# Weight blocks of 1 MB loaded in two transfers of half their columns

**Trace summary.** The page is one execution under the profiler, slowest core; times in us unless marked ns, Lnnn a source line. Parts: engine busy times, 40 slices in busy tenths (PEclk is TensorE's granted clock), DMA queues, the critical chain, the costliest instruction groups (busy, mean ns, idle before and its releaser), DMA issues.

```text
span 254.1 us, 3419 instructions; the slowest of 8 cores (250.7 to 254.1 us)
## 1 busy us (share of the span) xinstructions
PE 217.6 (86%) x1502; PEld 134.0 (53%) x1502; DVE 49.7 (20%) x107; ACT 53.2 (21%) x87; POOL 13.9 (5%) x28
## 2 busy tenths in 40 slices
PE   0479999999999999999998969889999966766672
PEld 0454443446566446666885647556666444434341
DVE  0183320557413110601011021120000200000002
ACT  2089100864410335010110310011101010003002
POOL 8300070001000000000000000000000000000000
PEclk9999999999999999999999979999999999999998
DMA  7999999999999999999999999999999999999911
GB/s 145 251 313 339 331 346 334 335 346 333 333 342 323 332 342 338 320 348 333 339 348 328 342 337 324 334 334 339 337 339 331 337 339 347 315 348 344 297 76 41
DMA packets 12343, 79.78 MB, mean 314 GB/s; under 512 B 1503, under 2 KB 1787, under 8 KB 3368
## 3 DMA queue, kind: packets, MB, share of 16 engines
q1 hardware_dynamic: 11832, 78.79, 93.1%
q0 software_dynamic: 352, 0.63, 1.0%
q10 hardware_dynamic: 144, 0.13, 0.3%
HBM read 79.29 MB, written 0.26 MB: 313 GB/s over the span
## 4 chain that ended last, share of the span: by engine, by line
PE 62%; DMA 30%; ACT 2%; DVE 2%; issue 1%; SPq 0%; DVEq 0%; ACTq 0%
PE acc L668 27%; DMA raw<-wstream 25%; PE acc L729 11%; PE acc L832 6%; PE acc L784 5%; DMA xt<-x_t 5%; PE acc L857 3%; PE acc L771 1%; PE acc L752 1%; PE acc L681 1%; PE acc L722 1%; PE acc L809 1%; PE acc L945 1%; PE acc L826 1%; DVE xt L478 1%
## 5 line engine op out<-in xcount | busy, mean ns | idle before, releaser
L668 PE MATMUL acc<-raw,hw 128*64 128x256 f32 x320 | 35.9, 381 | 1.7 <-DMA raw<-wstream 1.6
L668 PE MATMUL acc<-raw,xn_own 128*64 128x256 f32 x288 | 33.9, 383 | 0.0
L668 PEld LDWEIGHTS acc<-raw,hw 128*64 128x64 f32 x320 | 22.4, 137 | 14.6 <-DMA raw<-wstream 2.8
L729 PE MATMUL acc<-xt,raw 128*128 128x512 f32 x64 | 28.2, 595 | 0.0
L668 PE MATMUL acc<-raw,act_t 128*64 128x256 f32 x160 | 19.5, 385 | 9.6 <-DMA raw<-wstream 9.6
L668 PEld LDWEIGHTS acc<-raw,xn_own 128*64 128x64 f32 x288 | 19.6, 137 | 11.4 <-issue 1.7
L668 PEld LDWEIGHTS acc<-raw,act_t 128*64 128x64 f32 x160 | 11.2, 136 | 17.6 <-DMA raw<-wstream 10.1
L729 PEld LDWEIGHTS acc<-xt,raw 128*128 128x128 f32 x64 | 12.0, 190 | 15.2 <-issue 14.3
L707 PE MATMUL acc<-ident,xt 128*128 128x128 f32 x32 | 5.5, 345 | 11.0 <-DMA ident<-ident_d 9.7
L784 PE MATMUL acc<-raw,xt 128*128 128x512 f32 x32 | 14.3, 594 | 0.0
L832 PE MATMUL acc<-sc_scaled,xr 128*128 128x256 f32 x64 | 14.1, 381 | 0.0
(11 more groups left out here) (201 smaller groups left out, 196.6 us busy)
## 6 DMA issues: line engine op xcount, KB each, us to landing
raw<-wstream SPq DMA_DIRECT2D x70, 1024.0 KB, 25.2
xt<-x_t SPq DMA_DIRECT2D x4, 512.0 KB, 8.5
raw<-kstream SPq DMA_DIRECT2D x4, 512.0 KB, 16.5
raw<-wstream SPq DMA_DIRECT2D x1, 512.0 KB, 31.3
raw<-wstream SPq DMA_DIRECT2D x2, 256.0 KB, 28.3
swt<-sgu_wt POOLq DMA_DIRECT2D x1, 256.0 KB, 11.8
mask_f<-score_mask POOLq DMA_DIRECT2D x1, 128.0 KB, 10.4
out<-y ACTq DMA_DIRECT2D x1, 128.0 KB, 2.6
```

Source lines behind the costliest of these rows:

```text
L668: mm = pe.matmul(dst[h * T:(h + 1) * T, :], lhs(k), w[:, k, h * DV:(h + 1) * DV], start=(first and k == 0), stop=(last and k == 3), skip_g ...
L729: mm = pe.matmul(bank[B_K[hd]], w[:, k, :], xt[:, k, :], start=(k == 0), stop=(k == KD - 1))
```

**Timings so far.**

| | before |
|---|---|
| time, median of 3 runs | 256.39 us (255.67 to 256.6) |
| the profiled execution's own time | 256.0 us |
| its span on the slowest core (core 7) | 254.1 us |
| spans of the 8 cores | 250.7 to 254.1 us |
| PE (matmul) busy | 217.6 us, 86% |
| DVE / ACT / POOL busy | 49.7 / 53.2 / 13.9 us |
| DMA moved | 79.78 MB in 12343 packets, mean 314 GB/s |
| SyncE's queue (q1) | 11832 packets, 78.79 MB, 93.1% of 16 engines' span |
| share of the chain of waits | PE 62%, DMA 30% |

**Task.**

```python
xn = rms_norm(h, norm1_w)
u, v, q, k, vg, r, g_lr, gate_a, gate_b = split(xn @ w_in + b_in)
ya = chunked_sgu(gelu(u), gelu(v), ...)                       # gMLP branch
yb = gla(q, k, vg, log_sigmoid(g_lr @ w_gk2 + b_gk) / 16, r, gla_norm_w)
h += (sigmoid(gate_a) * (ya @ w_a) + sigmoid(gate_b) * (yb @ w_b)) @ w_out
xn2 = rms_norm(h, norm2_w)
h += (silu(xn2 @ w_gate) * (xn2 @ w_up)) @ w_down             # width 2816
out = rms_norm(h, final_norm_w)
```

**Change tried.** Each block of `wstream` but the last one is loaded by two transfers, columns 0 to 1023 and columns 1024 to 2047, one after the other on SyncE's queue. Both count on the slot's semaphore, and `arrived` waits for the counts of both. The k blocks, `x_t` and the last block are loaded as before.

```diff
         def arrived(eng, name, i=0):
             b = AT[name, i]
             slot = RING[b][0]
-            eng.wait_ge(landed[slot], 16 * (1 + sum(RING[n][0] == slot for n in range(b))))
+            eng.wait_ge(landed[slot], 16 * sum(1 if ORDER[n][0][0] == "k" else 2 for n in range(b + 1) if RING[n][0] == slot))
...
                 else:
-                    sp.dma_start(dst[:, :], wstream[STORED.index((name, i))]).then_inc(landed[slot], 16)
+                    for n in range(2):
+                        cs = slice(n * BLK // 2, (n + 1) * BLK // 2)
+                        sp.dma_start(dst[:, cs], wstream[STORED.index((name, i))][:, cs]).then_inc(landed[slot], 16)
```

**After the run.** New time over old: 1.0404, so slower.

| | before | after |
|---|---|---|
| time, median of 10 runs | 255.65 us (255.16 to 257.38) | 266.35 us (264.53 to 267.43) |
| ratio, 95% interval | | 1.0404 [1.0372, 1.0435] |
| spans of the 8 cores in the profiled execution | 250.7 to 254.1 us | 259.7 to 263.5 us |
| DMA packets, slowest core | 12343 | 22423 |
| DMA bytes, mean rate over the span | 79.78 MB, 314 GB/s | 79.78 MB, 303 GB/s |

What follows compares the result with a forecast made beforehand. The prediction took the weight stream as the bound, 73.4 MB or 217 us at 338 GB/s, and expected the same rate; it gave no sum of terms for its 256.2 us, range 252.5 to 260.0 us.

Steps and rivals of the forecast that it cites:

- the weight stream sets the end: Chain of waits: 63.7 of the 64.6 us up to the last weight block go on weight transfers; TensorE only follows.
- 70 more transfers and their completions cost little: SyncE's queue: 70 more transfers, 8,960 more rows and 70 more sets of completion signals, same bytes, same rate expected.
- The step that failed first: k's four 512 KB transfers, rows of 4 KB, ran at 335 GB/s against 333 to 338, so the same rate.
- The step that failed with it: Drain at 242 to 244 us: 25 GB/s per engine against 21 under full load, so a small row cost hides.
- The way to a slower end: Weight stream: reads of 4 KB out of 8 KB rows, with twice the completions, cost 1.5%, 3.3 us, about 259.7 us.
- The hope that smaller transfers would let the engines finish more evenly: Drain at the end: less may be queued per engine, so engines may end some 2 us closer together.

**Why the prediction was wrong.**

The change made the kernel 4.0% slower (266.35 us against 255.65 us; the forecast was 256.2 us, with the rate of the weight stream unchanged). The loss has two causes, both in the rate at which the weights stream in, and neither is the number of transfers.

**The first cause is the row of 4 KB.** A DMA engine spends time on each row besides its bytes. The most frequent packet record is 309 ns for 8 KB and 159 ns for 4 KB, so 8 KB of data take 9 ns more in two rows. With each half stored contiguously, which leaves only the shorter rows (and the harmless transfers), the mean packet time per 8 KB rose by nearly that, from 389.1 to 397.6 ns. Each of the 16 engines carries 73.4 MB / 16 / 8 KB = 560 such pieces, so 560 x 8.5 ns = 4.8 us. That mean is the rate in another form (16 x 8 KB / 389.1 ns is 337 GB/s), so the 4.8 us say only that the stream lost the time. That the rows lost it is shown by the 9 ns and by two more kernels. Two transfers per block with rows of 8 KB lost nothing (ratio 1.0012), and rows of 2 KB, whose most frequent record of 84 ns makes 336 ns for 8 KB, cost 5.9%. Whether a row's time goes at its reading or its writing is not shown. The kernel with contiguous halves was measured 4.7 us slower (260.43 against 255.77 us, ratio 1.0176). The Trainium skill, page "DMA: Bandwidth & Descriptors", section "Why small descriptors are slow (HBM only)", has a fixed overhead of about 3 cycles for each packet beside one cycle for each 32 bytes; by these figures of the Trainium skill that is an estimate of 1.2% for 4 KB against 8 KB (262 against 259 cycles). The direction agrees, but the records show 2.9% (318 against 309 ns), and the measurement decides.

**The second cause is the step of 8 KB between the rows.** Each transfer reads 4 KB and skips 4 KB. With the halves stored contiguously the ratio went from 1.0404 to 1.0176, so this part is 2.3% of the time, some 5.8 us. It is no matter of the gap: with the rows 12 KB apart the ratio was 1.0179, as if they were contiguous, and with 16 KB it was 1.0352. The trace shows it as packets that take longer. From 20 to 60 us the mean per 8 KB was 421 ns against 397 ns for contiguous halves, and the rate 308 against 326 GB/s. That is some 0.74 MB less by 60 us (40 us x 18.6 GB/s), 2.3 us at 327 GB/s. By 240 us the weight stream is 1.02 MB behind that of contiguous halves in the mean of the eight cores, 3.1 us, and its last packet ends 4.9 us later (254.8 against 249.9 us). So the other 1.8 us arise after 240 us, while the last blocks come in; what makes them is not shown. The Trainium skill, page "DMA: Bandwidth & Descriptors", section "Latency and other measured facts", tells of copies between HBM tensors whose rows lie a large power of two apart (512 KiB to 8 MiB), which are slower, and of a step of 4 MiB that recovers when it is padded by 4 KiB; it calls channels that alias an inference. The runs here agree with it in kind, at steps of 8 and 16 KB against 12 KB. That HBM channels are the place of the collision was only argued, here as well, and no run here separates powers of two from multiples of 8 KB.

Point by point:

- That the weight stream sets the end was right. The last landing moved by 9.3 us (245.06 to 254.32 us), and the 9 us behind it did not change.
- That 70 more transfers and their completions cost little was right: two transfers per block with rows of 8 KB took 255.92 us, ratio 1.0012. That run also clears TensorE: its matmuls on the slowest core were busy for 231.8 us, against 217.6 us before, and it was no slower. After the change the two cores that share the longest span, 263.5 us, have 223.5 and 233.7 us.
- **The step that failed first** was to take the rate from the transfers for k: they have rows of 4 KB and moved 335 GB/s between 14 and 20 us, as much as rows of 8 KB later, so the rate was to stay. With contiguous rows of 4 KB it went from 335 to 327 GB/s, 2.4% less. A stretch of 6 us on one core, with 2 MB of data, cannot show that. Windows of 8 us of the kernel before differ by more with one and the same row size (330 to 346 GB/s between 28 and 60 us on the slowest core), and between 14 and 20 us the eight cores range from 332 to 345 GB/s before and from 293 to 353 after. Their mean before, 339 GB/s, shows no loss either; why those first rows of 4 KB ran so well stays open. And k's rows lie contiguously, so they said nothing of the second cause.
- **The step that failed with it** was that a cost per row hides: an engine alone moves 25 GB/s and one under load 21, so something shared was to set the rate and leave room for the rows. It does not hide. Most packets take the most frequent time (309 ns is the median too) and some much longer (the mean is 389 ns). The time per row is added to all of them, while the excess stays as it was: 80 ns per 8 KB before (389 less 309) and 80 ns with contiguous rows of 4 KB (398 less 318).
- The way to a slower end that was priced at 259.7 us named the right place, reads of 4 KB out of rows of 8 KB, but put 3.3 us on it together with the completions. The completions cost nothing that can be measured, the step cost about 5.8 us, and the rows as such another 4.5 to 4.7 us.
- The hope that smaller transfers would let the engines finish more evenly, some 2 us closer together, did not come true: on the slowest core there was the same 100 GB/s at a DMA share of a quarter, 10 us later.

**What to carry to other kernels.**

In a kernel that streams weights at the DMA engines' pace, keep the rows of a transfer long: the cost per row adds up even where many packets take longer for another reason (389 ns in the mean, 309 ns most often), and here it could be read from the most frequent packet time of each size, times the rows per engine. If a block has to be cut, cut it by partitions, or lay the pieces out contiguously on the host; a cut by columns leaves a step between the rows, and here steps of 8 and 16 KB cost about as much again as the shorter rows (2.3 and 1.7 points of the ratio, against 1.8). A short window of other traffic cannot vouch for a rate to 2 or 3%, when windows of that length scatter as much.

**What was not expected of the hardware.**

- The rate under a step of 8 KB swings over several microseconds. In slices of 6.6 us it goes from 239 to 352 GB/s early on and from 292 to 377 GB/s later (core 4); with contiguous halves the eight cores have a mean of 326 GB/s from 20 to 60 us, against 308.
- A step of 16 KB cost no more than one of 8 KB (ratio 1.0352 against 1.0404), and one of 12 KB nothing that can be measured beside the rows (1.0179 against 1.0176).
